# Weight chunks loaded in two halves, and the relative-bias rows skewed in a copy of their own

**Profile.** How to read it: one execution, slowest core, us unless ns; L and a number is a source line. 1 busy time by engine, 2 the same in 40 slices (tenths; PEclk the granted TensorE clock), 3 DMA queues, 4 the chain that set the end, 5 groups by cost and what they waited for, 6 DMA issues and landing times.

```text
span 882.1 us, 12548 instructions
## 1 busy us (share of the span) xinstructions
PE 837.6 (95%) x5093; PEld 744.0 (84%) x5093; DVE 571.6 (65%) x823; ACT 476.7 (54%) x676; POOL 2.1 (0%) x6
## 2 busy tenths in 40 slices
PE   6875879999999999999999999999999999999997
PEld 6775768888888889999788888888999999999986
DVE  4663675766654457777657655545666688887863
ACT  5563956544453455666564444535555846567341
POOL 0000000000000000000000000000000000000000
PEclk9988899999999999999999999999999999999999
DMA  8665465655555545443557655555474434442541
GB/s 259 202 153 108 143 200 181 210 181 184 190 191 191 191 145 191 143 143 117 191 160 227 190 181 181 183 191 172 145 237 144 144 118 154 152 142 104 186 149 49
DMA packets 121417, 148.28 MB, mean 168 GB/s; under 512 B 3336, under 2 KB 98064, under 8 KB 121232
## 3 DMA queue, kind: packets, MB, share of 16 engines
q1 hardware_dynamic: 118680, 143.14, 49.6%
q10 hardware_dynamic: 2392, 3.29, 2.1%
q0 software_dynamic: 288, 1.05, 0.6%
HBM read 144.84 MB, written 2.62 MB: 167 GB/s over the span
## 4 chain that ended last, share of the span: by engine, by line
PE 78%; DVE 8%; DMA 6%; ACT 6%; issue 1%; SPq 0%; ACTq 0%; DVEq 0%
PE bank L496 16%; PE bank L498 16%; PE bank L497 16%; PE bank L438 6%; PE bank L439 6%; PE bank L440 6%; DMA raw<-in_lru_w_in 5%; DVE wlo L1486 4%; ACT whi L969 2%; PE bank L851 2%; PE bank L445 1%; PE bank L446 1%; PE bank L447 1%; PE bank L645 1%; DVE a_rc L1664 1%
## 5 line engine op out<-in xcount | busy, mean ns | idle before, releaser
L1486 DVE TENSOR_TENSOR wlo<-raw,whi 128x1024 fp32r<-128x1024 f32 (+1 forms) x268 | 313.6, 1211 | 139.6 <-ACT whi L969 139.5
L969 ACT ACTIVATE whi<-raw 128x1024 fp32r<-128x1024 f32 (+1 forms) x268 | 267.0, 1047 | 221.1 <-PE bank L498 94.3
L438 PE MATMUL bank<-xhi,whi 128*128 128x256 f32 x576 | 166.6, 289 | 14.1 <-ACT whi L969 14.1
L440 PE MATMUL bank<-xhi,wlo 128*128 128x256 f32 x576 | 164.2, 285 | 0.0
L439 PE MATMUL bank<-xlo,whi 128*128 128x256 f32 x576 | 164.2, 285 | 0.0
L496 PE MATMUL bank<-whi,xhi 128*128 128x512 f32 x384 | 151.6, 395 | 0.8 <-DVE xlo L1518 0.7
L498 PE MATMUL bank<-whi,xlo 128*128 128x512 f32 x384 | 149.8, 390 | 0.0
L497 PE MATMUL bank<-wlo,xhi 128*128 128x512 f32 x384 | 149.5, 389 | 0.0
L438 PEld LDWEIGHTS bank<-xhi,whi 128*128 128x128 f32 x576 | 111.8, 194 | 15.9 <-ACT whi L969 15.1
L439 PEld LDWEIGHTS bank<-xlo,whi 128*128 128x128 f32 x576 | 111.9, 194 | 0.1
L440 PEld LDWEIGHTS bank<-xhi,wlo 128*128 128x128 f32 x576 | 111.7, 194 | 0.0
(11 more groups left out here) (312 smaller groups left out, 1189.4 us busy)
## 6 DMA issues: line engine op xcount, KB each, us to landing
raw<-in_ffn_w_in SPq DMA_DIRECT2D x88, 512.0 KB, 4.6
raw<-in_w_in SPq DMA_DIRECT2D x24, 1024.0 KB, 5.1
raw<-in_ffn_w_out SPq DMA_DIRECT2D x20, 1024.0 KB, 5.0
raw<-in_attn_w_qkv SPq DMA_DIRECT2D x12, 1024.0 KB, 5.1
raw<-in_lru_w_in SPq DMA_DIRECT2D x7, 1024.0 KB, 10.4
raw<-in_lru_w_out SPq DMA_DIRECT2D x4, 1024.0 KB, 5.0
raw<-in_attn_w_o SPq DMA_DIRECT2D x4, 1024.0 KB, 5.1
raw<-in_w_out SPq DMA_DIRECT2D x4, 1024.0 KB, 5.2
```

The lines of the kernel that those rows point to most:

```text
L438: nc.tensor.matmul(dst, wh, hi, start=start, stop=False, skip_group_check=shared)
L440: return nc.tensor.matmul(dst, wl, hi, start=False, stop=stop, skip_group_check=shared)
L969: nc.scalar.activation(whi[:, c % RING, part], raw[:, c % RAWS, part], ACT.Copy).then_inc(hi_done, 1)
L1486: nc.vector.tensor_tensor(wlo[:, c % RING, part], raw[:, c % RAWS, part], whi[:, c % RING, part].bitcast(F32), ALU.subtract).then_inc(lo_d ...
```

**Starting point.**

| what | before |
|---|---|
| time, median of 3 runs (lowest to highest) | 884.23 us (882.71 to 885.68) |
| profiled execution: its own time / its span | 883.9 / 882.1 us |
| PE busy | 837.6 us (95%) |
| DVE (VectorE) busy | 571.6 us (65%) |
| ACT (ScalarE) busy | 476.7 us (54%) |
| mean traffic over the span | 168 GB/s |
| PE busy, slices 1 to 8 of 40 (22 us each), in tenths | 6 8 7 5 8 7 9 9 |
| PE busy, slices 9 to 39, in tenths | 9 in every slice |
| from issue to landing of a 1 MB `lru_w_out` chunk, median | 5.0 us |
| the same of the 1 MB `lru_w_in` chunks, median of 7 | 10.4 us |

**Reference program.**

```python
def rg_lru_block(x, w_in, b_in, conv_w, conv_b, gate_w, gate_b, lam, w_out, b_out):
    u = x @ w_in + b_in
    gate_branch, rec = u[..., :1024], u[..., 1024:]
    rec = causal_depthwise_conv(rec, conv_w, conv_b)          # 4 taps
    gl = blockwise(rec, gate_w) + gate_b                      # two gates, 4 blocks
    r_gate, i_gate = sigmoid(gl[0]), sigmoid(gl[1])
    log_a = -8.0 * r_gate * softplus(-lam)
    a, mult = exp(log_a), sqrt(-expm1(2.0 * log_a))
    h = linear_recurrence(a, mult * (i_gate * rec))           # scan over 256 tokens
    return (gelu(gate_branch) * h) @ w_out + b_out

def first_block(x, ...):
    h = x
    for layer in range(2):
        h = h + (rg_lru_block, stick_breaking_attention)[layer](rms_norm(h, mix_norm[layer]), ...)
        h = h + swiglu_ffn(rms_norm(h, ffn_norm[layer]), ffn_w_in[layer], ffn_w_out[layer])
    return rms_norm(h, final_norm)

# in moba_attention of the last block
rel_own = qpos[:, None] - offs[None, :]
logits = q @ k.T * scale + bias_table[:, t5_bucket(rel_own)]  # 8 heads
```

**Modification.** Each chunk is loaded by two transfers (four in `ffn_in`, where each was two), one half of it each, with a semaphore for each half: the load of a half waits only for VectorE's part of that half in the buffer's previous chunk, and ScalarE's part waits only for its own half. The bias table is written to DRAM once (8 x 384); eight copies DRAM to DRAM on SyncE's queue, one in each of eight chunks of the first feed-forward, repeat its rows 128 times, and the later read takes them from there. The accumulation of `lru_b_out` into `h` (GpSimd's queue) starts after chunk 3 of `rec` and no longer after the first transposes. The load of chunk 1 is issued behind the parameter rows; the parameters' transposes come in the middle of chunk 0, and the constants, the bias table's matmul and its copy out of PSUM move ahead of splits and convolutions that they stood behind.

```diff
@@ -90,12 +90,9 @@
 
 
 PIECES = [0] + [1] * (CHUNKS - 1)
-for _name in ("gates_a", "gates_b"):
-    PIECES[STAGES[_name][0]] = 2
 for _layer in range(2):
     for _c in range(2 * FFN_PAIRS):
         PIECES[STAGES[f"ffn_in{_layer}"][0] + _c] = 2
-    PIECES[STAGES[f"ffn_out{_layer}"][0] + FFN_PAIRS // 2] = 2
 
 
 OUT_ORDER = ((0, 0), (1, 0), (0, 1), (1, 1))
@@ -240,7 +237,8 @@
         ple = over("ple", 42, [P, 2, D])
 
         bank = [ctx.enter_context(nc.psum_tensor(f"bank{n}", [P, PAIR], F32)) for n in range(8)]
-        bias_dram = nc.dram_tensor("bias_scratch", (P, 8, 384), F32, kind="Internal").ap()
+        bias_dram = nc.dram_tensor("bias_scratch", (8, 384), F32, kind="Internal").ap()
+        bias_skew = nc.dram_tensor("bias_skew", (P, 8, 384), F32, kind="Internal").ap()
 
         def cst(name, n=128):
             return const[:, CONST[name]:CONST[name] + n]
@@ -261,7 +259,7 @@
         s_x = [sem(f"x_in{n}") for n in range(2)]
         s_ident, s_gain, s_par, s_const, s_p, s_relb = map(
             sem, ("ident_in", "gain_in", "par_in", "const_in", "p_in", "relb_in"))
-        raw_full = [sem(f"raw_full{n}") for n in range(RAWS)]
+        raw_full = [[sem(f"raw_full{n}_{half}") for half in range(2)] for n in range(RAWS)]
         hi_done, lo_dve = map(sem, ("hi_done", "lo_dve"))
 
         chunk_done = sem("chunk_done")
@@ -277,6 +275,7 @@
         sp_abs, tap_ready, rc_hi, rc_lo, sq_dve = map(
             sem, ("sp_abs", "tap_ready", "rc_hi", "rc_lo", "sq_dve"))
         w_first = [sem(f"w_first{n}") for n in range(4)]
+        bias_rows = sem("bias_rows")
         lru_const, gate_mm, gate_read, a_ready, mult_ready, y_ready, y_hi, y_lo = map(
             sem, ("lru_const", "gate_mm", "gate_read", "a_ready", "mult_ready", "y_ready", "y_hi", "y_lo"))
         sig_ready, gt_mm, g_hi, g_lo, acc_mm, acc_read = map(
@@ -319,41 +318,52 @@
 
         @block.sync
         def _(sp):
-            def load(c, *pieces):
-
-                slot = c % RAWS
-                if c >= RAWS:
-                    sp.wait_ge(lo_dve, parts_done(c - RAWS, parts(c - RAWS)))
-                for dst, src in pieces:
-                    sp.dma_start(dst, src).then_inc(raw_full[slot], 16)
-
             def tiles(c, n):
 
                 return raw[:, c % RAWS, :].rearrange("p (k n) -> p k n", n=n)
+
+            def load(c, dst, src):
+
+                half = dst.shape[1] // 2
+                for part in range(2):
+                    if c >= RAWS:
+                        sp.wait_ge(lo_dve, parts_done(c - RAWS, (part + 1) * parts(c - RAWS) // 2))
+                    rows = slice(part * half, (part + 1) * half)
+                    sp.dma_start(dst[:, rows], src[:, rows]).then_inc(raw_full[c % RAWS][part], 16)
 
             def stage(name, src, first=0, end=None):
                 c0, n, _ = STAGES[name]
                 for c in range(first, n if end is None else end):
-                    load(c0 + c, (tiles(c0 + c, src(c).shape[-1]), src(c)))
+                    load(c0 + c, tiles(c0 + c, src(c).shape[-1]), src(c))
 
             def gates(name, n):
                 c = STAGES[name][0]
-                load(c, *[(raw[:, c % RAWS, g * HALF:(g + 1) * HALF].rearrange("p (k n) -> p k n", n=S),
-                           w_gate[n][:, g]) for g in range(2)])
+                for g in range(2):
+                    sp.wait_ge(lo_dve, parts_done(c - RAWS, (g + 1) * parts(c - RAWS) // 2))
+                    sp.dma_start(raw[:, c % RAWS, g * HALF:(g + 1) * HALF].rearrange("p (k n) -> p k n", n=S),
+                                 w_gate[n][:, g]).then_inc(raw_full[c % RAWS][g], 16)
 
             def ffn(layer):
                 c0 = STAGES[f"ffn_in{layer}"][0]
                 for c in range(2 * FFN_PAIRS):
-                    load(c0 + c, *[(tiles(c0 + c, WIDE)[:, :, u * S:(u + 1) * S], w_ffn_in[(layer, *IN_ORDER[c], u)])
-                                   for u in range(2)])
+                    for part in range(2):
+                        sp.wait_ge(lo_dve, parts_done(c0 + c - RAWS, part + 1))
+                        rows = slice(2 * part, 2 * part + 2)
+                        for u in range(2):
+                            sp.dma_start(tiles(c0 + c, WIDE)[:, rows, u * S:(u + 1) * S],
+                                         w_ffn_in[(layer, *IN_ORDER[c], u)][:, rows])\
+                                .then_inc(raw_full[(c0 + c) % RAWS][part], 16)
+                    if layer == 0 and 6 <= c < 14:
+                        sp.wait_ge(bkt_out, 16)
+                        sp.dma_start(bias_skew[:, c - 6, :], bass.AP(bias_dram.tensor, (c - 6) * 384, [[0, P], [1, 384]]))\
+                            .then_inc(bias_rows, 16)
                 c0 = STAGES[f"ffn_out{layer}"][0]
                 for c in range(FFN_PAIRS):
-                    n, k = divmod(4 * c, 2 * FFN_PAIRS)
-                    if k + 4 <= 2 * FFN_PAIRS:
-                        load(c0 + c, (tiles(c0 + c, WIDE), w_ffn_out[layer, n][:, k:k + 4]))
-                    else:
-                        load(c0 + c, (tiles(c0 + c, WIDE)[:, 0:2], w_ffn_out[layer, 0][:, k:]),
-                             (tiles(c0 + c, WIDE)[:, 2:], w_ffn_out[layer, 1][:, 0:2]))
+                    for part in range(2):
+                        n, k = divmod(4 * c + 2 * part, 2 * FFN_PAIRS)
+                        sp.wait_ge(lo_dve, parts_done(c0 + c - RAWS, part + 1))
+                        sp.dma_start(tiles(c0 + c, WIDE)[:, 2 * part:2 * part + 2], w_ffn_out[layer, n][:, k:k + 2])\
+                            .then_inc(raw_full[(c0 + c) % RAWS][part], 16)
 
             x_in = t["x"][0].rearrange("(a p) d -> p a d", p=P)
             for half in range(2):
@@ -361,7 +371,6 @@
                 sp.dma_start(h[:, :, cols], x_in[:, :, cols]).then_inc(s_x[half], 16)
             for n in range(4):
                 sp.dma_start(tiles(0, S)[:, 2 * n:2 * n + 2, :], w_in[4][:, 2 * n:2 * n + 2, :]).then_inc(w_first[n], 16)
-            stage("rec", lambda c: w_in[4 + c], 1, 2)
             rows = (
                 (0, "ffn_norm", t["ffn_norm"].rearrange("l (t p) -> (l t) p", p=P)),
                 (0, "final_norm", t["final_norm"].rearrange("(t p) -> t p", p=P)),
@@ -382,6 +391,7 @@
                 for half in range(2):
                     sp.dma_start(prow[r0:r0 + 1, 1, 64 * half:64 * half + 64],
                                   t[name[0] + "_norm_gain_2"]).then_inc(s_par, 16)
+            stage("rec", lambda c: w_in[4 + c], 1, 2)
             sp.dma_start(small[0:32, 84:92], t["rel_bias_2"]).then_inc(s_relb, 16)
             sp.dma_start(p_tok[:, :, :], t["p_2"][0, 0].rearrange("(a p) d -> p a d", p=P))\
                 .then_inc(s_p, 16)
@@ -415,7 +425,7 @@
             def output_bias():
 
                 pool.wait_ge(sq_ready, 4)
-                pool.wait_ge(chunk_done, 4)
+                pool.wait_ge(chunk_done, STAGES["rec"][0] + 3 + 5)
                 for a in range(2):
                     nc.gpsimd.dma_start(h[:, a, :], bass.AP(t["lru_b_out"].tensor, 0, [[0, P], [1, D]]),
                                         accum_op=ALU.add).then_inc(bout_in, 16)
@@ -617,11 +627,12 @@
                     last.then_inc(gate_mm if q < 3 else chunk_done, 1)
 
             c0, _, b0 = STAGES["rec"]
-            columns_first(c0, b0, xhi, xlo, x_lo, 0)
+            columns_part(c0, b0, xhi, xlo, 0, 4, x_lo, 0)
             parameters()
+            columns_part(c0, b0, xhi, xlo, 4, DT, x_lo, 0)
             columns(None, c0 + 1, b0 + 1, xhi, xlo)
+            bias_table()
             columns(None, c0 + 2, b0 + 2, xhi, xlo)
-            bias_table()
             columns(None, c0 + 3, b0 + 3, xhi, xlo)
             pe.wait_ge(par_done, 1)
             pe.wait_ge(bkt_done, 1)
@@ -966,11 +977,12 @@
                 part = slice(n * width, (n + 1) * width)
                 if c == 0:
                     act.wait_ge(w_first[n], 16)
+                else:
+                    act.wait_ge(raw_full[c % RAWS][n], landed(c))
                 nc.scalar.activation(whi[:, c % RING, part], raw[:, c % RAWS, part], ACT.Copy).then_inc(hi_done, 1)
 
             def split(c):
 
-                act.wait_ge(raw_full[c % RAWS], landed(c))
                 if c >= RING:
                     act.wait_ge(chunk_done, c + 1)
                 for n in range(parts(c)):
@@ -1049,13 +1061,13 @@
                     split_part(0, j + 1)
             nc.scalar.preload_act_table_set("natural_log_exp_and_others")
             split(1)
-            split(2)
             lam = par[:, COL["lam"]:COL["lam"] + 8]
             act.wait_ge(par_done, 1)
             link(nc.scalar.activation(sp_a, lam, ACT.Abs))
             link(nc.scalar.activation(sp_a, sp_a, ACT.Exp, scale=-1.0))
             nc.scalar.activation(lb_b, lb_a, ACT.Exp)
             nc.scalar.activation(sp_a, sp_a, ACT.Ln, bias=1.0).then_inc(sp_abs, 1)
+            split(2)
 
             def last_tap(j):
 
@@ -1135,9 +1147,7 @@
             rec_hi(2)
```

(15 more changed lines are left out.)

**Predicted.** TensorE was taken as the limit from about 132 us, so gains had to come from the mixer before it. Terms of 14.7, 5, 3 and 2 us made 25, less 3 for the accumulation, about 22: 862 us, range 854 to 872.

**After the run.** Faster: a run takes 3.1% less time than it did.

The time went from 883.83 us (median of 4 runs) to 856.48 us (median of 4, 855.25 to 857.51): a ratio of 0.9688, 95% interval 0.9666 to 0.9710. The profiled execution took 855.25 us, its span is 853.5 us (882.1 before). TensorE is busy for 829.9 us (97%).

A forecast was written before the change was run, and what follows sets the result against it.

The forecast's parts named there:

- the bias table: Recurrent mixer, largest term: ScalarE's 14.68 us idle behind the table's repeated write goes, 14.7 us.
- The first mis-sized term: Mixer's start: chunk 2 lands at about 24 us, not 28.5; VectorE's convolutions start about 5 us sooner.
- The second mis-sized term: Mixer: 3 us taken off the sum because the moved accumulation now meets the loads of chunks 6 and 7.
- The third term: Mixer: ScalarE's wait of 3.77 us for the table's copy, which now comes earlier, gives about 3 us.
- The fourth: Feed-forward's first load, 6.09 us on the chain: halves should give about 2 us.
- The copies, charged at nothing: First feed-forward: eight copies of 196 KB fall where TensorE is the limit and transfers have room (share 0.58); no cost.
- The way to slower: Each copy holds the queue about 3.6 us and the accumulation stalls the mixer: 29 us against 25, 888 us; slower 0.03.

**Why the prediction was right, and which terms it mis-sized.**

The prediction was 862 us, with a range of 854 to 872; 856.48 us lies in it, and the gain is 27.4 us where 22 were forecast. The mechanisms that it named were right. Two sizes were not, and one gain it did not name: TensorE's clock.

The main cause of the outcome is the bias table. Before, it was written to DRAM 128 times over from eight partitions, and a weight load issued behind that write landed after 28.70 us; ScalarE waited 14.68 us of them. The prediction took 14.7 us for this. With the table's part of the change alone the kernel took 868.87 us, 15.2 less than before: more than half of the whole.

The rest, 12 us, is the mixer's start and the entry to the first feed-forward. Added one after the other to the kernel with the new table, each against the kernel before of its own series: the order of constants and parameters takes it to 865.68 us (18.7 us under before, 3.6 of them new), the loads in halves to 859.79 (24.3 under, 5.5 new), the late accumulation to 856.48 (27.4 under, 3.1 new). The single steps have intervals of some 2 us either way. Another sequence divides them differently: put in last, the halves take 11.1 us off (867.59 without them).

In the two profiles the lead over the kernel before is 29.0 us at the entry to the first feed-forward (the profiled execution of the kernel after is the fastest of its four, so this is some 1 us more than the medians say). It is made up of 8.6 us for the start, 4.3 for the waits for the bias table's copy out of PSUM, 1.2 lost again beside the moved accumulation, 14.8 for the table's write and 2.5 for the feed-forward's first load; the prediction had 5, 3, 3, 14.7 and 2.

The first mis-sized term is the start. The prediction expected, from the accumulation's going and the earlier first half, that the load of chunk 2 (the third of the mixer's weight chunks) would land at 24 us and not at 28.5, and that the first convolution would come 5 us earlier. ScalarE rounded its halves at 19.9 and 21.3, and the first convolution began 8.8 us earlier (32.47 to 23.69); at the fourth convolution, where VectorE has done the same work in both kernels, 8.6 us of that stood (50.52 to 41.92). The accumulation is the largest part of it, as the prediction said: with it alone put back, the second half was rounded at 27.35, and the first convolution began 6.1 us later (29.77). Whole-chunk loads alone put it off by 1.6 us (25.33), the old order of constants and parameters alone by 2.1 (25.79); the prediction gave the order no share in the start. In the kernel's time the accumulation's 6.1 us came to 3.3 (859.79 us with it put back).

The second mis-sized term is the deduction of 3 us for the accumulation's new place, beside the loads of chunks 6 and 7. ScalarE waited 1.02 us for chunk 7 and not at all for chunk 6, and the lead fell by 1.2 us there. The reason is the halves: with them chunk 6 was issued from 34.69 us on, ahead of the accumulation at 39.21. With whole-chunk loads and the accumulation late, chunk 6 was issued at 40.17, ScalarE waited 6.71 us, and the kernel took 867.59 us; moving the accumulation early again gave 865.68. So the late accumulation gains 3.3 us with halves and nothing that can be seen without them. Without the halves the deduction would have been too small.

The third term, 3 us for ScalarE's wait for the table's copy out of PSUM, stood for more than that wait. The lead grew by 2.1 us from the fourth convolution to chunk 6, where ScalarE's wait of 3.77 us had been, and by 2.2 more up to chunk 7, because TensorE had waited for the same copy. Before, it was busy for 0.14 of 5.00 us from 45 to 50 us and then ran at a granted clock of 0.50 (1.2 GHz) from 50 to 55, so that ScalarE's sigmoids waited 1.9 us for its products. In the kernel after it was busy for all of 35 to 60 us at a clock of 1.00, and these waits are gone. With the old order of constants and parameters alone put back, a wait of 3.67 us for the copy, TensorE's gap, its clock of 0.50 and 1.8 us of the sigmoids' waits were there again, and the kernel took 859.66 us, 3.2 more, the order's share of the start included.

The fourth, 2 us for the feed-forward's first load in halves, came out near 2.5: the lead grew from 26.5 us at chunk 8 to 29.0 at the first add into `h`. With whole-chunk loads it did not grow (16.5 and 16.6 us). The copies, charged at nothing, cost nothing: TensorE stayed busy for 40.00 of 40.00 us beside them.

The way to slower that the prediction named, each copy holding the queue like an eighth of the old write, did not come: even with all eight in front of chunk 8's load the kernel took 858.89 us, 2.4 more. What the old write cost hung on its form. In 74 to 82 us of the kernel before, it and the loads behind it kept the transfer engines at a share of 0.51, 0.42 of it the write's, and 8 packets were under way at once for 75% of the time. The Trainium skill's page "DMA: Bandwidth & Descriptors" (section "Why a DMA increments its semaphore by 16 and not by 1") says that a transfer runs on the largest number of engines, up to 16, that divides the slowest dimension on both sides; for eight partitions that is eight. The share of 0.51 and the 8 packets agree with it; the trace does not tell one transfer engine from another, so that the idle half were always the same ones is not shown.

Left open: the last 0.4 us of the lead (29.0 at the entry to the feed-forward, 28.6 at the end) was not traced, the halves were not tried on the kernel before without the other parts, no run moved the table's copy out of PSUM alone, and none wrote the table 128 times from more partitions or on another queue.

**What to carry to other kernels.**

Look at what a wait on a load stands behind, on other queues too: here a write from eight partitions, which ScalarE had issued in 0.54 us, let a weight load of another queue land after 28.70 us, while half of the transfer engines' time went unused. Write such data once, and repeat it in a copy with many rows in a stretch where TensorE is the limit. A change of the loads' granularity and a moved transfer are not independent: here the moved one paid only when the loads that it met were already on their way. And ask of a small copy that one engine waits for who else waits: here it was TensorE too, which came back at half its clock.

**What the runs showed of the hardware that was not expected.**

The trace's packet records give both ways of repeating the table. The old write's 1,024 packets of 1.5 KB took 205 ns each on average and ran from 52.4 to 83.2 us. The 1,024 packets of the same size that the eight copies DRAM to DRAM made took 75 ns each, so the copies were cheaper by packet too, and not only spread wider. The eight packets that now write the table once took 78 ns each; why those of the repeated write took longer was not traced.

Smaller transfers took more engine time, but none that shows in the kernel's time. SyncE's queue took 449 us of all 16 engines without the copies (53.2% of 853.5 us, less 5 us for them), where it had taken 438 (49.6% of 882.1). The median landing went from 5.0 us for 1 MB of `ffn_w_out` to 4.2 us for 0.5 MB: a transfer of half the size is far from twice as fast, but two in a row, each with its own wait, let ScalarE begin earlier, and the halves took 5.5 us off the kernel with the accumulation still early. The Trainium skill's page "DMA: Bandwidth & Descriptors" (section "Bandwidth", "Measured") advises transfers of at least 1 MiB for throughput, from transfers that GpSimd issued. The engine time agrees with it; the kernel's time went the other way, as here the waits for a landing counted and the transfers' share in the feed-forward is 0.6.
